# Two-layer hybrid decoder trunk on one core: 22 small TensorE products in the first layer's expert pairs, and one ScalarE eviction moved earlier in the second layer

## The chip, the core and the metric

The kernel runs on one core of a Trainium2 chip, as one launch. Five engines work in it side by side: TensorE (PE in the profile, with its weight loads as PEld), VectorE (DVE), ScalarE (ACT), GpSimd (POOL), and SyncE (SP), which only issues transfers. The metric is the device time of one execution in microseconds (us), the median of several runs.

## What is computed

Two layers (DEPTH = 2) over 512 tokens of width 1024, then a final RMS norm. Per layer:

```python
h = h + token_mixer(rms_norm(h, ln1_g[l]), ...)   # four mixers, each gated and projected, then w_out
h = h + hier_moe(rms_norm(h, ln2_g[l]), ...)      # top-1 group of 4, top-2 of its 8 experts
...
hdn = jax.nn.silu(xb @ w1[e]) * (xb @ w3[e])      # one expert: 1024 -> 256 -> 1024
return hdn @ w2[e]
```

All 32 experts are used in each layer, and each has 3 MB of float32 weights, so an expert stage reads 192 MB.

## The kernel before

**Engines and order.** The order of every engine's work is written by hand, one straight program per engine, with semaphores between them. A wait that stands in an engine's program holds all that follows it on that engine.

**A layer on TensorE.** First `half(q)` for q = 0 to 23: products with `w_in` for the mixers, whose weights come through a ring of four slots (`raw`, split into a high and a low part `ringH` and `ringL`, so that three fast products stand for one exact one, L619 to L621). Halves 0 to 3 are the "G" halves, one for each tile of 128 tokens; they fill PSUM banks 0 and 1 in turn. Then four `branch` passes with the gate columns, `out_half` with `w_out`, the router, and the 16 expert pairs `pair(p)` with p = 0 to 15 (`NP` = 16, `LAST` = 15, `HALVED` = 2). A pair multiplies two experts at once: `up_product` (L1053 with `xT`, 16 products of 4 instructions each), the next pair's row transposes (L1045), two transposes of the hidden rows (L1065), and the down products (L1053 with `hT`). Its weights lie in four slots (`SLOTS`); SP issues the load of a later pair when the up product that frees the slot is done (`hold` on `up_filled`, L373).

**The end of a layer on TensorE.** After pair 15 the program reads from SBUF how many further windows of 64 slots the fullest expert needs (`window_range`, two register loads, L378 and L379), and jumps over the code for them when there are none (`eng.If(own)`, L385). For these inputs there are none. Counted in the built program, the code that is jumped over has 245 instructions on TensorE. Behind it stands `combine_last` (L625, L626, L631), which adds the last two pairs' rows and the rows read back from DRAM (`yb`, four loads of 1 MB, L584) to the residual. In the first layer the second layer's norm and first halves follow; in the second layer the output.

**Instructions.** A float32 product is four instructions on TensorE (two weight loads and two passes), a fast float32r one or a transpose is two. Before the first layer's jump stand 7391 instructions of TensorE, before the second layer's jump 15063, the skipped ones included.

**Start of the second layer.** ScalarE evicts the turned, normed rows (`norm_h`, L1219), sums squares of a tile (`row_squares`, L1192), splits a weight unit (`split_h`, L1206), and evicts a "G" half with `front_out` (L1223 and L1224): the gate columns through Silu, 16 further columns by copy, and then the half's PSUM bank is free (`bank_freed`). Half 2 waits for the bank of half 0.

`keep_warm(n, b)` issues n products of `lgT` with itself into bank b that nobody reads; before, it is called only at the start of the program.

Of the kernel before, what the change touches and what calls it, by code (L numbers as in the profile page):

```python
# [5 lines left out]
L, D, S, P = 2, 1024, 512, 128  # L6
# [33 lines left out]
def w13_slot(p):  # L40

    return (p % SLOTS, p // SLOTS) if p < LAST else (0, LAST // SLOTS + 1)
# [45 lines left out]
def trunk(nc, a, out):  # L88
# [102 lines left out]
    def small(name, shape, dt=f32):  # L191
        n = int(np.prod(shape[1:])) * 4
        t = sb(name, shape, dt, at[0])
        at[0] += -(-n // 32) * 32
        return t
# [5 lines left out]
    lgT = small("lgT", [P, P])  # L201
# [53 lines left out]
    def bank(b, n=512):  # L255
        return ps[:, b * 512:b * 512 + n]

    A = [2, 3, 4, 5, 6, 7]
# [90 lines left out]
    def front(ring, c0=0, c1=2):  # L349
        return ring[:].rearrange("p r n -> p (r n)")[:, c0 * FRONT // 2:c1 * FRONT // 2]  # L350
# [20 lines left out]
    def hold(eng, s, value):  # L371

        eng.wait_ge(s, value).then_inc(held, 1)  # L373
# [240 lines left out]
    def _(pe):  # L614
        mm = nc.tensor.matmul
# [7 lines left out]
        def token_rows(x, y, first, last):  # L623
            t, cc = x // 2, slice(x % 2 * 512, (x % 2 + 1) * 512)
            mm(bank(SUM_BANKS[x]), tok_of[y][:, tmc(t)], yH[y][:, cc], start=first, stop=False, skip_group_check=True)  # L625
            return mm(bank(SUM_BANKS[x]), tok_of[y][:, tmc(t)], yL[y][:, cc], start=False, stop=last, skip_group_check=True)  # L626
# [3 lines left out]
            pe.wait_ge(y_back[t].h, y_back[t].at(lay, 16))  # L630
            mm(bank(SUM_BANKS[x]), ident, yb[t][:, 1, cc], start=False, stop=True, skip_group_check=True).then_inc(sum_filled.h, 1)  # L631

        def keep_warm(n, b):

            for _ in range(n):
                mm(bank(b, P), lgT[:], lgT[:], start=True, stop=True)

        def spread_gain(b):

            for c in range(2):  # L640
                last = mm(bank(b + c), one_row, gain_row[:, c * 512:(c + 1) * 512], start=True, stop=True)
            last.then_inc(gain_ready.h, 1)
# [7 lines left out]
        for lay in range(L):  # L650
# [375 lines left out]
            def tile_counts():  # L1026
                mm(bank(A[5])[:, P:P + NE], ones, taken[:], start=True, stop=True, skip_group_check=True).then_inc(counts_filled.h, 1)
# [11 lines left out]
            def list_weights(rhs):  # L1039
                return list_product(lambda x: rhs[:, x].rearrange("p a e -> p (a e)"), 384, 2 * NP)  # L1040
# [15 lines left out]
            def up_product(b, x_t_, s, k0=0, k1=KD):  # L1056

                for k in range(k0, k1):
                    w = [w13[s][x][:].rearrange("p m (k n) -> p m k n", k=KD)[:, :, k, :] for x in range(2)]
                    last = two_experts(bank(b).rearrange("p (m n) -> p m n", m=2), x_t_[:, k * P:(k + 1) * P], w, k == 0, k == KD - 1)  # L1060
                return last

            def transpose_hidden():
                for k in range(2):
                    last = nc.tensor.transpose(ps[:, A[4] * 512 + k * P:A[4] * 512 + (k + 1) * P],  # L1065
                                               hid[:].rearrange("p (q k) -> p k q", k=2)[:, k, :], ident)
                return last

            def down_half(p, c):
                for k in range(2):  # L1070
                    w = [w2[(2 * p + x) % W2_SLOTS][:, k, c * 512:(c + 1) * 512] for x in range(2)]
                    last = two_experts(bank(A[c]), hT[:, k, :], w, k == 0, k == 1)
                return last

            def pair_rows(p):

                pe.wait_ge(rows_in[p % 3].h, rows_in[p % 3].at(lay, 16 * (p // 3 + 1)))
                transpose_rows(xg[p % 3]).then_inc(x_turned.h, 1)
# [29 lines left out]
            def pair(p):  # L1108
                s, n = w13_slot(p)
                pe.wait_ge(x_copied_a.h, x_copied_a.at(lay, p + 1))  # L1110
                if p:
                    pe.wait_ge(x_copied_d.h, x_copied_d.at(lay, p + 1))
                if p == LAST:
                    pe.wait_ge(hidden_ready.h, hidden_ready.at(lay, 3))
                    pe.wait_ge(g1_in.h, g1_in.at(lay, 16))
                    spread_gain(A[2])
                if p == 0:
                    pe.wait_ge(w13_in[s].h, w13_in[s].at(lay, 64 * (n + 1)))
                    up_product(0, xT, s, 0, 4)
                    pe.wait_ge(x_copied_d.h, x_copied_d.at(lay, 1))  # L1120
                    up_product(0, xT, s, 4, 8).then_inc(up_filled.h, 1)
                    tile_counts()
                    pe.wait_ge(list_weights_ready.h, list_weights_ready.at(lay, 1))
                    list_weights(w_rhs).then_inc(list_weights_filled.h, 1)
                elif p < NP - HALVED:
                    pe.wait_ge(w13_in[s].h, w13_in[s].at(lay, 64 * (n + 1)))
                    up_product(0, xT, s).then_inc(up_filled.h, 1)
                else:
                    for c in range(2):
                        pe.wait_ge(w13_half_in[p - NP + HALVED][c].h, w13_half_in[p - NP + HALVED][c].at(lay, 64))  # L1130
                        last = up_product(0, xT, s, 4 * c, 4 * c + 4)
                    last.then_inc(up_filled.h, 1)
                if p + 1 < NP:
                    pair_rows(p + 1)
                else:
                    hold(pe, last_low.h, last_low.at(lay, 1))
                    hold(pe, tokens_ready.h, tokens_ready.at(lay, 1))
                    for x in range(2):
                        token_rows(x, 0, True, False)
                pe.wait_ge(hidden_ready.h, hidden_ready.at(lay, p + 1))  # L1140
                transpose_hidden().then_inc(hidden_turned.h, 1)
                pe.wait_ge(hidden_copied.h, hidden_copied.at(lay, p + 1))
                pe.wait_ge(w2_in[p % 3].h, w2_in[p % 3].at(lay, 32 * (p // 3 + 1)))
                for c in range(2):
                    last = down_half(p, c)
                    if p == LAST:
                        last.then_inc(last_down.h, 1)
                if p < LAST:
                    last.then_inc(down_filled.h, 1)

            for p in range(NP):
                pair(p)
# [32 lines left out]
    def _(act):  # L1185
# [8 lines left out]
        for lay in range(L):  # L1194
# [13 lines left out]
            def bank_full(q):  # L1208
                act.wait_ge(bank_filled.h, bank_filled.at(lay, q + 1))
# [5 lines left out]
            def norm_h(t):  # L1215
                b = NORM_BANKS[t]
                for c in range(2):
                    act.wait_ge(rows_turned.h, rows_turned.at(lay, 2 * t + c + 1))
                    fn(uH[:, 4 * c:4 * c + 4, tmc(t)], bank(b + c).rearrange("p (k n) -> p k n", k=4), ACT.Copy).then_inc(rows_high.h, 1)  # L1219

            def front_out(q):
                bank_full(q)
                fn(sr[:, q, :], bank(q % 2, 256), ACT.Silu)  # L1223
                fn(rank_in[:, q, 0:16], bank(q % 2)[:, 256:272], ACT.Copy).then_inc(bank_freed[q % 2].h, 1)  # L1224

            def row_squares(t):
                if lay == 0:
                    act.wait_ge(x_in[t].h, 16)
                else:
                    act.wait_ge(sum_added.h, sum_added.at(lay, 2 * t - 6))  # L1230
                squares(lay, t, junk)

            row_squares(0)
            if lay == 0:
                act.wait_ge(gain_ready.h, 1)
                fn(g1[:, 0:512], bank(6), ACT.Copy).then_inc(gain_ready.h, 1)
                act.wait_ge(cst_in.h, 32)
                fn(front(ringH, 0, 1), front(raw, 0, 1), ACT.Copy).then_inc(front_high.h, 1)
                row_squares(1)
                norm_h(0)  # L1240
                act.wait_ge(w_in_slot[0].h, w_in_slot[0].at(0, 16))
                fn(front(ringH, 1, 2), front(raw, 1, 2), ACT.Copy).then_inc(unit_high.h, 1)
                row_squares(2)
                norm_h(1)
                row_squares(3)
                front_out(0)
                norm_h(2)
                norm_h(3)
                front_out(1)
                split_h(2)  # L1250
            else:
                norm_h(0)
                row_squares(1)
                row_squares(2)
                norm_h(1)
                norm_h(2)
                row_squares(3)
                split_h(2)
                front_out(0)
                norm_h(3)  # L1260
                front_out(1)
            act.wait_ge(squares_summed.h, squares_summed.at(lay, NT))
# [1017 lines left out]
```

## Time and profile before

| | |
|---|---|
| runs | 1411.76, 1414.33, 1414.54 us; median 1414.33 |
| the profiled execution | 1411.23 us, its span 1409.4 us |
| TensorE busy | 1347.3 us, 96% of the span |
| mean granted TensorE clock | 0.985 of full speed |
| chain that ended last | PE 76%, DMA 10%, DVE 4%, SP's queue 4%, ACT 3%, "issue" 1% |
| DMA in the expert stages | 400 to 421 GB/s, engines all busy |

The span runs from the first to the last instruction; the execution's own time is 1.8 us longer. The chain follows the work back from the last instruction, at each step to what released it. "issue" in it is time in which an engine waited for nothing that the profile shows. [...]

### The profile page before, as it was taken

The numbers are of one execution on the slowest core, as the hardware profiler recorded it, in microseconds if no ns is written. First come the engines' busy times: TensorE is split into PE (matmuls) and PEld (weight loads), VectorE is DVE, ScalarE is ACT, GpSimd is POOL, SyncE is SP. The second block draws the span as 40 slices with busy tenths as digits, with TensorE's granted clock in tenths as the row PEclk, the third lists the DMA queues.
The fourth block names the chain that finished last, engine by engine and source line by source line (L and its number), as shares of the span: only waits on it lengthen the run. The fifth ranks groups of instructions, "written<-read, shape, count | busy, mean of one in ns | idle before, by whom it ended". The sixth has DMA issues, their size and how long they took to land.

```text
span 1409.4 us, 18412 instructions
## 1 busy us (share of the span) xinstructions
PE 1347.3 (96%) x7300; PEld 923.0 (65%) x7300; DVE 453.7 (32%) x991; ACT 453.4 (32%) x838; POOL 489.1 (35%) x239
## 2 busy tenths in 40 slices
PE   9999999999999999898899999999999999989896
PEld 8788777888887533333488887778888874333333
DVE  5424754101324321111325247540014152111124
ACT  5423577222332211111353237752233321111111
POOL 4625333556550111110145453345656311111101
PEclk9999999999999999999999999999999999999998
DMA  8513221325388999999962232223433989999995
GB/s 279 182 61 112 91 62 53 111 75 172 95 292 321 400 420 419 419 421 415 363 220 75 90 98 76 75 76 96 151 113 136 322 324 412 420 421 420 418 414 209
DMA packets 134069, 328.65 MB, mean 233 GB/s; under 512 B 16600, under 2 KB 96616, under 8 KB 111454
## 3 DMA queue, kind: packets, MB, share of 16 engines
q1 hardware_dynamic: 125342, 311.75, 59.1%
q0 software_dynamic: 8640, 15.69, 2.9%
q8 instruction: 60, 0.98, 0.3%
q14 instruction: 27, 0.22, 0.1%
HBM read 309.63 MB, written 33.55 MB: 243 GB/s over the span
## 4 chain that ended last, share of the span: by engine, by line
PE 76%; DMA 10%; DVE 4%; SPq 4%; ACT 3%; issue 1%; POOL 1%; DVEq 0%; POOLq 0%; ACTq 0%
PE ps L619 17%; PE ps L621 16%; PE ps L620 16%; PE ps L1053 15%; DMA w<-in_w 10%; SPq L511 4%; PE ps L849 1%; PE ps L856 1%; PE ps L835 1%; DVE bT L1717 1%; PE ps L1045 1%; POOL ringL L1514 1%; PE ps L1065 1%; PE ps L946 1%; PE ps L625 1%
## 5 line engine op out<-in xcount | busy, mean ns | idle before, releaser
L619 PE MATMUL ps<-uH,ringH 128*128 128x512 f32 x688 | 269.4, 392 | 0.0
L621 PE MATMUL ps<-uH,ringL 128*128 128x512 f32 x688 | 267.8, 389 | 0.0
L620 PE MATMUL ps<-uL,ringH 128*128 128x512 f32 x688 | 267.8, 389 | 0.0
L1053 PE MATMUL ps<-w,xT 128*64 128x512 f32 x1024 | 227.5, 596 | 6.7 <-DMA w<-in_w 5.9
L1053 PEld LDWEIGHTS ps<-w,xT 128*64 128x64 f32 x1024 | 76.3, 138 | 152.0 <-issue 146.5
L1514 POOL TENSOR_TENSOR ringL<-raw,ringH 128x2048 fp32r<-128x2048 f32 x28 | 129.6, 4634 | 101.4 <-ACT ringH L1206 101.4
L1053 PE MATMUL ps<-w,hT 128*64 128x512 f32 x512 | 125.5, 635 | 30.6 <-DMA w<-in_w 18.3
L1562 POOL TENSOR_TENSOR ringL<-raw,ringH 128x2048 fp32r<-128x2048 f32 x32 | 147.3, 4602 | 4.5 <-ACT ringH L1362 4.5
L619 PEld LDWEIGHTS ps<-uH,ringH 128*128 128x128 f32 x688 | 129.1, 188 | 27.9 <-issue 0.7
L621 PEld LDWEIGHTS ps<-uH,ringL 128*128 128x128 f32 x688 | 129.2, 188 | 26.9
L620 PEld LDWEIGHTS ps<-uL,ringH 128*128 128x128 f32 x688 | 129.2, 188 | 26.4
L1593 POOL DMA_INDIRECT y_dram<-yy,toks x28 | 28.3, 1009 | 310.2 <-DVE yy L2095 299.6
L1454 ACT ACTIVATE silu<-ps,slot_w 128x256 f32<-128x256 f32 x32 | 15.1, 473 | 329.1 <-PE ps L1053 313.0
L1565 POOL TENSOR_TENSOR merged<-merged,term 128x512 f32<-128x512 f32 x48 | 65.4, 1362 | 128.9 <-DVE term L1897 128.9
L1366 ACT ACTIVATE sig<-ps 128x512 f32<-128x512 f32 x64 | 38.3, 598 | 219.5 <-PE ps L621 219.4
L1897 DVE TENSOR_TENSOR term<-sig,ps 128x512 f32<-128x512 f32 x48 | 33.0, 688 | 233.7 <-PE ps L621 173.3
L1053 PEld LDWEIGHTS ps<-w,hT 128*64 128x64 f32 x512 | 37.4, 144 | 96.5 <-issue 79.2
L2095 DVE SCALAR_TENSOR_TENSOR yy<-xg,first_choice,ps 128x512 f32<-128x512 f32 x56 | 39.4, 745 | 136.9 <-PE ps L1053 136.9
L1560 POOL TENSOR_TENSOR bL<-braw,bH 128x512 fp32r<-128x512 f32 x32 | 42.2, 1320 | 118.2 <-ACT bH L1359 118.2
L619 PE MATMUL ps<-ringH,uH 128*128 128x512 f32 (+1 forms) x192 | 70.8, 369 | 1.8 <-ACT lgT L1224 1.1
L2049 DVE SCALAR_TENSOR_TENSOR hid<-silu,slot_w,ps 128x256 f32<-128x256 f32 x32 | 15.1, 473 | 177.3 <-ACT silu L1454 177.3
L621 PE MATMUL ps<-ringH,uL 128*128 128x512 f32 (+1 forms) x192 | 68.8, 359 | 0.0
(306 smaller groups left out, 1993.9 us busy)
## 6 DMA issues: line engine op xcount, KB each, us to landing
w<-in_w SPq DMA_DIRECT2D x176, 1024.0 KB, 17.8
raw<-in_w_in SPq DMA_DIRECT2D x52, 1024.0 KB, 5.3
w<-in_w SPq DMA_DIRECT2D x32, 512.0 KB, 18.3
raw<-in_w_out SPq DMA_DIRECT2D x8, 1024.0 KB, 5.5
yb<-y_dram SPq DMA_DIRECT2D x8, 1024.0 KB, 15.9
braw<-in_w_branch SPq DMA_DIRECT2D x24, 256.0 KB, 4.5
h_dram<-hs SPq DMA_DIRECT2D x2, 2048.0 KB, 9.8
y_dram<-attT SPq DMA_DIRECT2D x8, 512.0 KB, 10.5
```

The lines of the kernel that those rows point to most:

```text
L511: sp.dma_start(w13[s][x][:, m, c * 1024:(c + 1) * 1024], src).then_inc(w13_half_in[p - NP + HALVED][c].h, 16)
L619: mm(o, h, rh, start=first, stop=False)
L620: mm(o, h, rl_, start=False, stop=False)
L621: return mm(o, l, rh, start=False, stop=last)
L1053: ins = mm(o[r], lhs[:, r], rhs[x], start=first, stop=last, skip_group_check=True)
L1366: fn(sig[:, j % 2, :], bank(b), ACT.Sigmoid).then_inc(bank_freed[b].h, 1)
L1514: gp_.tensor_tensor(ringL[:, s, :], raw[:, s, :], ringH[:, s, :].bitcast(f32), ALU.subtract).then_inc(unit_low.h, 1)
L1560: gp_.tensor_tensor(bL[x][:], braw[x][:], bH[x][:].bitcast(f32), ALU.subtract).then_inc(branch_low.h, 1)
L1562: gp_.tensor_tensor(ringL[:, s, :], raw[:, s, :], ringH[:, s, :].bitcast(f32), ALU.subtract).then_inc(unit_low.h, 1)
L1565: gp_.tensor_tensor(merged[:, :, j, :], merged[:, :, j, :], by_tile(term[:, j % 2, :]), ALU.add).then_inc(term_added.h, 1)
L1897: v.tensor_tensor(term[:, j % 2, :], sig[:, j % 2, :], bank(A[5]), ALU.mult).then_inc(term_ready.h, 1)
L2095: last = v.scalar_tensor_tensor(yy[:, cc], xg[p % 3][:, cc], first_choice[:, p:p + 1], bank(A[c]), ALU.mult, ALU.add)
```

## The change

```diff
-        def keep_warm(n, b):
+        def keep_warm(n, b, cols=P):
 
             for _ in range(n):
-                mm(bank(b, P), lgT[:], lgT[:], start=True, stop=True)
+                mm(bank(b, cols), lgT[:], lgT[:, 0:cols], start=True, stop=True)
...
                 elif p < NP - HALVED:
+                    if lay == 0 and p > 2:
+                        keep_warm(2, A[5], P // 4)
                     pe.wait_ge(w13_in[s].h, w13_in[s].at(lay, 64 * (n + 1)))
                     up_product(0, xT, s).then_inc(up_filled.h, 1)
...
                 row_squares(1)
                 row_squares(2)
                 norm_h(1)
+                front_out(0)
                 norm_h(2)
                 row_squares(3)
                 split_h(2)
-                front_out(0)
                 norm_h(3)
                 front_out(1)
```

In the first layer, pairs 3 to 13 now issue two products of 128 by 32 columns into PSUM bank 7 ahead of the wait for their weights: 11 pairs, 22 products, 88 instructions of TensorE. Everything that TensorE does later stands 88 instructions further on: the first layer's jump is instruction 7479 instead of 7391, the second layer's 15151 instead of 15063. On TensorE, at the head of pair 3 (`hT` marks the pair before's down products, `xT` this pair's up products):

```order
 L1053 MATMUL ps<-w_4_70,hT 64x512
 L1053 MATMUL ps<-w_0_66,hT 64x512
+L636 MATMUL ps<-lgT 128x32 x2
 L1053 MATMUL ps<-w_30_64,xT 64x512
 L1053 MATMUL ps<-w_31_65,xT 64x512
```

The two products stand between the last down product of pair 2 and the first up product of pair 3; the same piece stands at ten more pairs.

On ScalarE, at the start of the second layer (`junk` is a sum of squares, `uH` turned rows, `ringH` a weight unit, `sr` and `lgT` a half's gate and rank columns), before:

```order
L1219 ACTIVATE uH<-ps 128x4x128 x2
L1192 ACTIVATE junk,ss<-hs 128x1024 x2
L1219 ACTIVATE uH<-ps 128x4x128 x4
L1192 ACTIVATE junk,ss<-hs 128x1024
L1206 ACTIVATE ringH<-raw 128x2048
L1223 ACTIVATE sr<-ps 128x256
L1224 ACTIVATE lgT<-ps 128x16
L1219 ACTIVATE uH<-ps 128x4x128 x2
```

and now (two lines of text were added further up, so L1221 is L1219 of before, and so on):

```order
L1221 ACTIVATE uH<-ps 128x4x128 x2
L1194 ACTIVATE junk,ss<-hs 128x1024 x2
L1221 ACTIVATE uH<-ps 128x4x128 x2
L1225 ACTIVATE sr<-ps 128x256
L1226 ACTIVATE lgT<-ps 128x16
L1221 ACTIVATE uH<-ps 128x4x128 x2
L1194 ACTIVATE junk,ss<-hs 128x1024
L1208 ACTIVATE ringH<-raw 128x2048
```

The eviction of half 0 has moved ahead of the turned rows of tile 2, a sum of squares and a weight split.

## Rows read from the trace of the kernel before

**Rows 1.** Stretches, first layer's pairs: us, busy PE, PEld, DVE, ACT, POOL, clock, DMA, GB/s.
```profile
500.00:510.00 10.00, 9.52 (x48) 3.78 (x46) 2.54 (x5) 1.89 (x6) 0.81 (x1) 1.00 1.02 418
...
640.00:650.00 10.00, 6.60 (x26) 2.09 (x24) 1.40 (x2) 0.55 (x3) 2.02 (x2) 0.83 1.01 418
```
**Rows 2.** Chain of waits, end of the first layer: start us, us, what.
```profile
687.85 0.43 PE ps L1053 x2
688.28 2.10 issue
690.37 0.47 PE ps L625
691.99 0.86 PE ps L631 x2
```
**Rows 3.** Chain of waits, end of the second layer.
```profile
1378.63 0.49 PE ps L1065 x2
...
1379.58 3.65 PE ps L1053 x16
1383.23 4.36 issue
1387.59 0.76 PE ps L625
1388.35 0.43 PE ps L626
...
1396.72 0.23 PE ps L626
1396.95 1.73 PE ps L631 x4
```
**Rows 4.** DMA queues of the whole run: packets, MB, share of 16 engines.
```profile
q8 instruction: 60, 0.98, 0.3%
```
**Rows 5.** Stretch in the second layer's branch stage.
```profile
1020.69:1049.16 28.47, 28.47 (x127) 23.60 (x126) 2.80 (x5) 7.04 (x8) 16.87 (x9) 1.00 0.29 93
```
**Rows 6.** DMA queues of the stretch 662 to 687.3 us.
```profile
q1 hardware_dynamic: 2861, 10.15, 100.8%
q0 software_dynamic: 144, 0.24, 2.5%
q14 instruction: 1, 0.01, 0.1%
```
**Rows 7.** DMA queues of the stretch 687.3 to 689 us.
```profile
q8 instruction: 1, 0.02, 4.1%
```
**Rows 8.** DMA queues of the stretch 1384.6 to 1386 us.
```profile
q8 instruction: 1, 0.02, 4.9%
```
**Rows 9.** Timeline of TensorE: the first up products of pair 15, both layers.
```profile
675.17 1.08 PE L1053 MATMUL ps<-w,xT 128*64 128x512 f32 x4
...
1369.11 3.65 PE L1053 MATMUL ps<-w,xT 128*64 128x512 f32 x16
```
**Rows 10.** Timeline, all engines, ends of both layers.
```profile
688.95 0.69 DVE L2074 TENSOR_TENSOR yL<-ps,yH 128x512 fp32r<-128x512 f32 x1 [1.02 <-ACT yH L1467]
...
1383.91 0.69 DVE L2074 TENSOR_TENSOR yL<-ps,yH 128x512 fp32r<-128x512 f32 x1 [0.79 <-ACT yH L1467]
```
**Rows 11.** Loads of `yb`: SP's timeline, and the tile's time from issue to landing.
```profile
673.44 8.47 SPq L584 DMA_DIRECT2D yb<-y_dram  x4
...
DMA to landing us min/median/max: 11.7/15.9/20.1
```
**Rows 12.** Stretches behind the two stalls.
```profile
690.00:692.00 2.00, 1.63 (x7) 1.40 (x8) 0.00 (x0) 0.00 (x0) 1.90 (x1) 1.00 1.00 418
...
1388.00:1390.00 2.00, 2.00 (x6) 1.52 (x6) 0.00 (x0) 0.00 (x0) 0.00 (x0) 0.50 0.03 8
```
**Rows 13.** Waits of TensorE, 466 to 700 us; then the chain's eight-transpose group.
```profile
PE ps L1053 <- DMA w<-in_w: 11.8, 5, 3.4
...
716.57 0.87 PE ps L660 x8
```
**Rows 14.** Timeline of the second layer's start, ScalarE, then TensorE.
```profile
705.85 1.09 ACT L1219 ACTIVATE uH<-ps 128x512 fp32r<-128x512 f32 x2 [1.75 <-PE ps L660]
710.29 1.09 ACT L1219 ACTIVATE uH<-ps 128x512 fp32r<-128x512 f32 x2 [3.36 <-PE ps L660]
...
714.37 0.20 ACT L1224 ACTIVATE lgT<-ps 128x16 f32<-128x16 f32 x1
...
714.82 0.36 PE L619 MATMUL ps<-ringH,uH 128*128 128x272 f32 x1 [1.11 <-ACT lgT L1224]
```

## The prediction

> **What bounds the kernel now.** I read the chain of waits first. It is TensorE nearly throughout the mixers, and the weights' transfers in the expert stages, where the DMA engines are all busy at 418 GB/s, whatever TensorE's clock does [rows 1]. Two pieces of the chain belong to neither. At the end of each layer TensorE finishes the last pair's down products and then stands still with nothing to wait for: 2.10 us in the first layer [rows 2] and 4.36 us in the second [rows 3]. Both pieces lie just behind the jump over the unused windows.
>
> So I looked at what moves code. Queue q8 carried 60 packets and 0.98 MB [rows 4], that is 16.4 KB a packet. TensorE's program has 15,389 instructions, so one packet is about 256 of them, and q8 is TensorE's program. Between two packets of an even stretch TensorE ran 127 products and 126 weight loads [rows 5], 253: a packet follows each 256 instructions. Then the stalls. From 662 to 687.3 us q8 moved nothing [rows 6]; one packet came between 687.3 and 689 [rows 7], and TensorE went on at 690.37. In the second layer one came between 1384.6 and 1386 [rows 8], and TensorE went on at 1387.59. [...]
>
> [...]
>
> **The change, part by part.** *88 instructions of shift.* [...] Both stalls go.
>
> First layer: 2.10 us. What is next there: the second half of `yL` is ready at 688.95 + 0.69 = 689.64 [rows 10], while the four token products that come first take 4 x 0.23, and the first half's two more, so TensorE asks for it at about 690.1. The first `yb` tile lands about 673.44 + 15.9 = 689.3 [rows 11] and is asked for at 689.7. Neither is late by these rows. If `yb` landed as late as 691.99, when TensorE first used it [rows 2], nothing would be gained here; I take 2.1, bounds 0 and 2.1.
>
> Second layer: 4.36 us of standing still, and what follows from it. [...] The 28 products from 1387.59 to 1396.95 took 9.36 us; at 0.23 they take 6.5. With no stall ahead of them I take the full clock, so 2.85 us more. Late next: the second half of `yL` at 1383.91 + 0.69 = 1384.60 [rows 10], asked for at 1383.23 + 6 x 0.23 = 1384.61; I take off 0.2. The last `yb` tiles are used behind all 28 products, from 1389.9 on, and DMA was nearly silent from 1388 on [rows 12]. Sum 7.0 us, bounds 4.2 (the clock falls all the same) and 7.2.
>
> *22 products.* No row shows a product of 32 columns. Eight transposes, passes of 128 columns each, take 0.87 us [rows 13], 0.109 a pass. A product is two passes, a pair has four: at most 0.44 us, and 0.11 if a pass goes with its columns; over 11 pairs 1.2 to 4.8 us. They stand ahead of a wait for weights that TensorE has anyway, 11.8 us in that stage [rows 13], and the transfers don't pause. SP issues a slot's load when its up product is done, at most 0.44 us later now, into a full queue. I take 0 on the path; uncovered, 4.8.
>
> *front_out(0).* Half 2 stood 1.11 us waiting for the bank that `front_out(0)` frees at 714.57 [rows 14]. Moved, it runs behind the turned rows of tile 1 at 705.85 + 1.09, in ScalarE's idle 3.36 us before those of tile 2 [rows 14], and half 0 is filled before tile 1 is turned, so ScalarE waits for nothing new. Its 0.5 us are covered by that idle time; without that cover they would delay tile 2. POOL's split and the tile 3 rows keep their time. The gain is 1.1 us, bounds 0.6 and 1.1.
>
> **Sum.** 2.1 + 1.1 + 7.0 = 10.2 us, all on the chain: the second layer's expert stage starts when TensorE gets there, so the first two gains reach the end. Against the profiled execution 1411.23 - 10.2 = 1401.0. The median of the runs shown lies 3.1 above that execution, and from it the sum is 1404.1. Two of three runs lie up there. I take **1403**.
>
> **Rivals.** [...] 8%.
>
> *The packet is a bystander.* If the jump costs its 2 to 4 us wherever it stands, only `front_out` is left: 1410.1, or 1413.2 from the median, no change to speak of. For it: the two stalls differ twofold although the program is the same; against it, TensorE goes on about 3 us behind a packet both times [rows 2, 3, 7, 8], in the first layer after 25 us without one [rows 6]. 12%. [...]
>
> *The clock falls anyway* in the second layer's end: 2.85 us less gained, 1403.9 to 1406.9. TensorE still idles there for the hidden rows and `yL`. 11%.
>
> **How the numbers follow.** The forecast has 69%. Its own range is 1399.5 (the profiled execution with 1.5 us of scatter) to 1408 (the products uncovered by 4.8). With the falling clock, which lies inside, that is 80%; I give **1399.5 to 1409**. Within 0.2% means 2.8 us, about what a measurement of this kernel tells from no change. Faster: 69 + 11 = 80%; same: 12%; slower: 8%.
>
> **What would show it.** In the profile after, the chain has no "issue" piece of over 0.5 us at either layer's end; the packets of q8 that came between 687.3 and 689 and between 1384.6 and 1386 come some 10 us ahead of the jump; `combine_last` in the second layer runs at a clock of 1.00 with 0.23 us a product; half 2 doesn't wait for L1226; DMA stays at 418 GB/s through the pairs. I am wrong if "issue" pieces of 2 us or more stay behind the jump, or if the up products of pairs 3 to 13 enter the chain in place of the weights.

## The result, and the profile after

The changed kernel takes 1403.34 us (median of 4 executions, 1402.83 to 1404.69) against 1413.37 us of the kernel before (4 executions, 1411.76 to 1414.54): a ratio of 0.9934 with a 95% interval of 0.9922 to 0.9946, 10.0 us less. The forecast was 1403.0 us, in a range of 1399.5 to 1409. The profiled execution took 1403.59 us, its span 1401.8 us.

The chain of waits at the end of the first layer, from the last up products of pair 15 on (start us, us, what):

```profile
681.25 3.65 PE ps L1053 x16
...
686.98 3.65 PE ps L1053 x16
690.63 0.43 PE ps L625
...
692.22 0.94 PE ps L631 x2
```

The end of the second layer, same columns:

```profile
1378.89 3.65 PE ps L1053 x16
1382.54 0.43 PE ps L625
1382.97 0.23 PE ps L626
...
1384.13 0.39 PE ps L625
...
1389.31 1.73 PE ps L631 x4
```

Against [rows 2] and [rows 3], both "issue" pieces are gone: the first product behind the jump starts in the hundredth of a microsecond in which the down products end. In the second layer a product takes 0.23 us from the second one on (one takes 0.39), and the 28 products from 1382.54 to 1389.31 take 6.77 us, not 9.36. The stretch behind the second jump shows why (us, busy PE, PEld, DVE, ACT, POOL, granted clock, DMA share, GB/s):

```profile
1384.00:1386.00 2.00, 2.00 (x10) 1.63 (x10) 0.93 (x2) 0.00 (x0) 1.59 (x1) 1.00 0.81 328
```

The clock is 1.00, where [rows 12] have 0.50 and [rows 3] 0.43 us a product. The jump itself has a record in the trace, in TensorE's instruction stream (`PEldq`): its least, median and greatest ns over the two layers, and when it began. Before, then changed:

```profile
L385 PEldq COMPARE_BRANCH  x2: 3367/4561/5755, 686.6 to 1381.4; - x2
```

```profile
L385 PEldq COMPARE_BRANCH  x2: 333/344/355, 688.9 to 1380.6; - x2
```

Before, the jump took 3.37 and 5.76 us, and began 1.7 and 1.8 us ahead of the end of the down products: that much of it was covered. The rest, and the 0.4 us from its end to the next product, are the "issue" pieces. Now it takes 0.36 and 0.33 us, all covered. The packets of q8 that lay beside the stalls, 0.9 us ahead of the end of the down products and 1.4 behind it, now start 15.3 and 15.9 us ahead of it. DMA queues, first of the stretch 674.5 to 676.5 us, then of 1366 to 1368 us:

```profile
q8 instruction: 1, 0.02, 2.9%
```

```profile
q1 hardware_dynamic: 219, 0.80, 99.6%
q8 instruction: 1, 0.02, 2.9%
```

From 676.5 to 692 and from 1368 to 1384 us q8 moved nothing, and TensorE crossed both jumps without it. Over the whole run q8 has 60 packets, as in [rows 4].

The start of the second layer, ScalarE's timeline, then TensorE's at half 2:

```profile
706.17 1.09 ACT L1221 ACTIVATE uH<-ps 128x512 fp32r<-128x512 f32 x2 [1.75 <-PE ps L660]
707.14 0.39 ACT L1225 ACTIVATE sr<-ps 128x256 f32<-128x256 f32 x1
707.40 0.20 ACT L1226 ACTIVATE lgT<-ps 128x16 f32<-128x16 f32 x1
710.62 1.09 ACT L1221 ACTIVATE uH<-ps 128x512 fp32r<-128x512 f32 x2 [3.01 <-PE ps L660]
```

```profile
710.77 0.37 PE L619 MATMUL ps<-ringH,uH 128*128 128x272 f32 x1
...
715.39 1.03 PE L660 MATMUL ps<-cst,ut 128*128 128x128 f32 x8
716.18 0.37 PE L619 MATMUL ps<-ringH,uH 128*128 128x272 f32 x1
```

`front_out(0)` runs in idle time that was 3.36 us [rows 14] and is still 3.01, and half 1 and half 2 (from 710.77 and 716.18) follow one another with the transposes alone between them: the wait of 1.11 us is gone.

The products in the pairs, TensorE's timeline at pairs 3 and 4, and TensorE's waits from 466 to 700 us:

```profile
505.13 3.65 PE L1053 MATMUL ps<-w,hT 128*64 128x512 f32 x16 [0.47 <-ACT hT L1439]
508.71 0.63 PE L636 MATMUL ps<-lgT 128*128 128x32 f32 x4
509.28 7.09 PE L1053 MATMUL ps<-w,xT 128*64 128x512 f32 x32
```

```profile
PE ps L1053 <- DMA w<-in_w: 6.3, 3, 3.7
```

Two products take 0.57 us, the same at all eleven pairs, 6.3 us for the 22. TensorE waits 5.5 us less for weights (11.8 in [rows 13]), which fits products that fill waits. DMA stays at 419 and 418 GB/s in the two stretches of [rows 1].

**Where the 7.6 us between the two profiled spans come from.** The changed kernel's execution began worse: its first transposes start at 11.07 us, those of before at 8.85. TensorE's timeline at the program's start, before, then changed:

```profile
8.85 1.94 PE L660 MATMUL ps<-cst,ut 128*128 128x128 f32 x8 [1.33 <-DVE ut L1648]
```

```profile
5.10 3.78 PE L641 MATMUL ps<-slot_of,rows_of 1*128 1x512 f32 x4 [0.89 <-DMA slot_of<-in_ln_g]
...
11.07 1.94 PE L660 MATMUL ps<-cst,ut 128*128 128x128 f32 x8 [0.62 <-DVE ut L1650]
```

Nothing changed lies ahead of it, and the other kernels below begin near one or the other of the two times (8.8 to 9.2 or 10.5 to 11.2 us), but for the one with the products at the start. Differences of marks along the chain, before and after, in us:

| from, to | before | after | difference | forecast |
|---|---|---|---|---|
| start, first transposes | 8.85 | 11.07 | +2.2 | |
| to the last up products of layer 1 (678.90, 681.25) | 670.05 | 670.18 | +0.1 | 0 |
| to the first `yb` product (691.99, 692.22) | 13.09 | 10.97 | -2.1 | -2.1 |
| to the transposes behind half 1 (716.57, 715.55) | 24.58 | 23.33 | -1.25 | -1.1 |
| to the end of layer 2's down products (1383.23, 1382.54) | 666.66 | 666.99 | +0.3 | 0 |
| to the last `yb` products (1396.95, 1389.31) | 13.72 | 6.77 | -6.95 | -7.0 |
| to the span's end (1409.4, 1401.8) | 12.45 | 12.49 | 0.0 | |

Without the first row that is -9.9 us, and the medians differ by 10.0.

### The profile page after: what moved, and what is told of

It is laid out like the page before. It is cut to its first block, busy times and chain, and to the rows that moved or that the text cites. A ratio compares the mean times of both kernels' runs of the same rounds, so it can differ in the third digit from the quotient of the medians.

```text
span 1401.8 us, 18500 instructions
## 1 busy us (share of the span) xinstructions
PE 1352.9 (97%) x7344; PEld 923.4 (66%) x7344; DVE 447.2 (32%) x991; ACT 453.4 (32%) x838; POOL 488.9 (35%) x239
## 4 chain that ended last, share of the span: by engine, by line
PE 78%; DMA 8%; DVE 4%; SPq 4%; ACT 3%; issue 1%; POOL 1%; DVEq 0%; POOLq 0%; ACTq 0%
PE ps L619 17%; PE ps L621 16%; PE ps L1053 16%; PE ps L620 16%; DMA w<-in_w 8%; SPq L511 3%; PE ps L849 1%; PE ps L856 1%; PE ps L1045 1%; PE ps L835 1%; DVE bT L1719 1%; PE ps L1065 1%; POOL ringL L1516 1%; PE ps L946 1%; PE ps L660 1%
```

## The experiments

My theory, an estimate ahead of the runs: the stalls hang on the jump's place in the order of TensorE's instructions, counted in blocks of 256, the instructions that go with one packet of q8 [rows 4, 5]. So 88 instructions of any kind take both away, and none, or 256, leave them: with `front_out` alone 1.1 us are gained. A shift is the number of instructions by which the jump stands further on than before. Rivals: the products themselves do it, or `front_out`; and, within the theory, whether the stall shrinks with the shift or goes at a step. Every edit is against the changed kernel. Differences are of the median against that of the kernel before on the same chip, with the 95% interval of the ratio.

**`front_out` alone.**

```diff
-                    if lay == 0 and p > 2:
-                        keep_warm(2, A[5], P // 4)
```

> Only front_out(0) moved, no products, so no shift of TensorE's code. [...] Rival (ScalarE's move alone changes what meets what and the stalls go with it): no issue pieces and about 1403.

Measured: 1411.41 against 1412.23 us, ratio 0.9995 (0.9986 to 1.0004). The chain at the two ends:

```profile
689.72 2.23 issue
691.95 0.47 PE ps L625
```

```profile
1384.56 4.47 issue
1389.02 0.77 PE ps L625
```

Both stalls stay. The 0.8 us less is in line with the 1.1, but too small for this measurement.

**The products alone.**

```diff
                 norm_h(1)
-                front_out(0)
                 norm_h(2)
                 row_squares(3)
                 split_h(2)
+                front_out(0)
```

> The 22 products without the move of front_out(0). Theory (the two parts add up): both stalls gone, half 2 waits again some 1.1 us for the bank of half 0, so 1.1 us above the change and 9 us below before. Rival (front_out(0) matters more once the first layer's stall is gone): more than 2 us above the change.

Measured: 1404.59 against 1412.57 us, ratio 0.9936 (0.9923 to 0.995), 8.0 less; no "issue" piece of note at either end.

**The change again, on that chip.**

> The change itself, as the base for the other two: 10 us below before.

Measured: 1403.07 us, ratio 0.9935 (0.9922 to 0.9948), 9.5 less. The two parts, 8.0 and 0.8, add up within the noise. The change is 1.5 us below the products alone, about the size of `front_out`'s 1.1, but the intervals overlap: by the runs' times alone that part isn't shown.

**The same shift from the program's start.**

```diff
         keep_warm(2 * WARM, 5)
+        keep_warm(22, 5, P // 4)
...
-                    if lay == 0 and p > 2:
-                        keep_warm(2, A[5], P // 4)
```

> The 22 products of 32 columns stand at the program's start, beside the warming products, and none in the pairs; front_out(0) moved as in the change. Same shift of 88 instructions at both jumps. Theory (shift of the code): no issue piece at either end and the change's time, 1403.3, within 1.5 us. Rival (the products in the pairs do it, by keeping TensorE busy between waits): both stalls are back, about 1412.3.

Measured: 1410.81 against 1412.23 us, ratio 0.999 (0.998 to 1.0). By the time alone the rival has won; the profile says otherwise. The ends of both layers, then the program's start:

```profile
695.14 3.65 PE ps L1054 x16
698.79 0.43 PE ps L625
```

```profile
1385.99 3.65 PE ps L1054 x16
1389.64 0.43 PE ps L625
```

```profile
1.28 12.15 PE L636 MATMUL ps<-lgT 128*128 128x128 f32 x56 [1.28 <-DVE windows L1645]
```

Both stalls are gone, as the theory has it. But the 12 passes that took 2.93 us at the start of the changed kernel are 56 that take 12.15, and the first transposes start at 19.34 us: 8.3 later than in the changed kernel. I had placed the products where nothing covers them. The 22 cost 9.2 us there, 0.42 each where the pairs have 0.285 (the start runs at a slower pace, see the last section), and that ate the gain.

**A shift by a whole block.**

```diff
-                    if lay == 0 and p > 2:
-                        keep_warm(2, A[5], P // 4)
+                    if lay == 0 and p > 5:
+                        keep_warm(8, A[5], P // 4)
```

> 64 products instead of 22 in the first layer's pairs (8 each in pairs 6 to 13), so a shift of exactly 256 instructions; front_out(0) moved. [...]

Measured: 1413.52 against 1412.23 us, ratio 1.0015 (1.0005 to 1.0024). The two ends, and q8 over the run:

```profile
692.10 1.93 issue
694.03 0.47 PE ps L625
```

```profile
1384.87 2.65 issue
1387.52 0.47 PE ps L625
```

```profile
q8 instruction: 61, 1.00, 0.3%
```

Three times the products, and both stalls are back: a shift by 256 leaves what no shift leaves, so by this run the place counts modulo 256. 256 more instructions are one more packet, 61 and not 60. The second piece is 1.7 us shorter than the 4.36 of before, in an execution that is the fastest of the twelve. The median lies 2.1 above `front_out` alone, and the profiles show where: from the first transposes to the start of pair 15's down products in the first layer (10.84 to 688.45 us) this kernel takes 677.6 us, `front_out` alone 675.6 (10.48 to 686.07). TensorE has hardly a wait for weights left there, 1.8 us against 13.3, so the products are no longer covered. From 466 to 705 us:

```profile
PE ps L1053 <- DMA w<-in_w: 1.8, 1, 1.8
```

**The second layer's jump alone.**

```diff
-                    if lay == 0 and p > 2:
+                    if lay == 1 and p > 2:
```

> The 22 products stand in pairs 3 to 13 of the second layer instead of the first; front_out(0) moved. The first layer's jump stands where it stood before, the second's is shifted by 88. Theory: the first stall stays (issue piece of 2 to 3.5 us), the second goes with its half clock: 7.0 + 1.1 us gained, 1405.3, so 2.1 us above the changed kernel. If the first stall is hidden anyway (by yb or by the weights' stream) then 1403.3. Rival (packet a bystander): 1412.3.

Measured: 1406.19 against 1412.23 us, ratio 0.9958 (0.9945 to 0.997), 6.0 less. The first layer's end, with the stall, and the second's, without:

```profile
691.14 2.32 issue
693.46 0.47 PE ps L625
```

```profile
1384.10 3.65 PE ps L1053 x16
1387.75 0.43 PE ps L625
```

Each jump is its own case. It is 2 us less than the 8.1 of the parts. A part of that may lie behind the first layer's stall: in the profiled execution, the slowest of six, the granted clock was 0.63 there from 693.5 to 698 us, and two `yb` products took 1.71 us, not 0.86. Whether the other five had it was not seen.

**88 waits in place of the products.**

```diff
-                        keep_warm(2, A[5], P // 4)
+                        for _ in range(8):
+                            hold(pe, s_init.h, 3)
```

> In place of the 22 products, 88 waits on a semaphore that has long been reached, 8 each in pairs 3 to 13 of the first layer; front_out(0) moved. The same 88 instructions of shift, and no product added. Theory (position of the jump): no issue piece at either end, the jump's own record short (about 0.35 us as in the change, not 3.4 and 5.8), 10 us below before. Rival (what counts is the additional work or heat of TensorE, or the bank that it writes): both stalls are back, 1 us below before.

Measured: 1402.15 against 1413.67 us, ratio 0.9923 (0.9909 to 0.9936), 11.5 less. No "issue" piece at either end, and the jump's record is as short as in the change:

```profile
L385 PEldq COMPARE_BRANCH  x2: 333/344/355, 686.5 to 1377.2; - x2
```

TensorE does no added work here, so the code's place alone brings what the products brought. From the change this kernel can't be told apart: the intervals of the two ratios overlap.

**Smaller shifts.** 4, 8, 14 and 10 products, by the pairs from which they stand. My theory for the first three, an estimate, was that the stalls shrink as the shift grows; the rival is a step.

```diff
-                    if lay == 0 and p > 2:
+                    if lay == 0 and p > 11:
```

> Only 4 products, in pairs 12 and 13, so 16 instructions of shift; front_out(0) moved. [...] Rival (all or nothing, a threshold in the position): the pieces are 2.1 and 4.4, 1 us below before, or both are gone and 10 below.

> 8 products, in pairs 10 to 13, so 32 instructions of shift; front_out(0) moved. [...] Rival (threshold): 4.4 and 2.1, or both gone.

> 14 products, in pairs 7 to 13, so 56 instructions of shift; front_out(0) moved. [...] Rival (threshold): 4.4 and 2.1, or both gone.

> 10 products, in pairs 9 to 13, so 40 instructions of shift, between 32 (stalls of 2.4 and 2.0 us) and 56 (none); front_out(0) moved. Gradual theory: pieces of about 1 us in both layers, 8 us below before. Step theory (q8's packet comes either about 3 us behind the start of the down products or ahead of them by 5 us and more, with nothing between): either 2 to 2.4 us in both layers and 7 us below before, or no piece at all and 10 us below.

(`p > 9`, `p > 6` and `p > 8` in the last three.) Measured: 16 instructions 6.8 us less (ratio 0.9954, 0.9939 to 0.9969), 32 7.0 less (0.9955, 0.9939 to 0.997), 56 10.8 less (0.9922, 0.9907 to 0.9938), and 40 5.4 less (0.996, 0.9947 to 0.9973). The ends with a shift of 32:

```profile
688.87 2.36 issue
691.22 0.47 PE ps L625
```

```profile
1382.70 2.00 issue
1384.70 0.47 PE ps L625
```

and of 56:

```profile
690.88 0.43 PE ps L625
```

```profile
1382.04 0.43 PE ps L625
```

The table puts the ends side by side: when q8's packet started, as the trace has it, against the end of the down products, and when TensorE went on, against that packet.

| shift | layer | packet against end of down products | "issue" piece | restart behind the packet |
|---|---|---|---|---|
| 0 (before) | 1 | 0.9 us ahead | 2.10 | 3.0 |
| 0 (before) | 2 | 1.4 behind | 4.36 | 2.9 |
| 0 (`front_out` alone) | 1 / 2 | 0.8 ahead / 1.5 behind | 2.23 / 4.47 | 3.0 / 3.0 |
| 0 (second layer's jump alone) | 1 | 0.7 ahead | 2.32 | 3.0 |
| 256 | 1 / 2 | 1.0 / 0.3 ahead | 1.93 / 2.65 | 2.9 / 2.9 |
| 16 | 1 / 2 | 0.7 / 0.8 ahead | 2.25 / 2.14 | 3.0 / 2.9 |
| 32 | 1 / 2 | 0.7 / 0.9 ahead | 2.36 / 2.00 | 3.0 / 2.9 |
| 40 | 1 / 2 | 6.5 / 6.2 ahead | none | |
| 56 | 1 / 2 | 11.0 / 10.3 ahead | none | |
| 88 (the change) | 1 / 2 | 15.3 / 15.9 ahead | none | |

TensorE goes on 2.9 to 3.0 us behind the packet wherever it stalls, so the piece is that less the packet's lead. In the first layer the lead doesn't grow with the shift up to 32 instructions, where it is under a microsecond; in the second it goes from 1.4 or 1.5 us behind to 0.8 ahead with the first 16 and hardly further. At 40 it is over 6 us in both. That is the step theory. At 40 the kernel seems to sit on the step: its eight executions spread from 1402.16 to 1409.66 us, the six of the change on that chip from 1402.36 to 1405.99, and its median, 5.4 less than before, is nearer to the kernels with stalls. But twelve executions of the whole block spread by 6.8 us, and the one profiled here is the fastest and has no stall; that the slower ones have one was not seen.

## Why the prediction was right, and where it wasn't

*What moved code.* Right: a packet of q8 follows 256 instructions (15,389 in 60 packets, 61 packets with 256 more), TensorE goes on 2.9 to 3.0 us behind it where it stalls, and a shift by one whole block leaves both stalls. The rival in which the packet is a bystander and the jump costs its time wherever it stands falls with the 88 waits, where the jump takes 0.33 and 0.36 us, and with the whole block, where it takes 3.22 and 4.05. The kernel didn't get slower either (8%): in every profile from a shift of 40 on TensorE goes on with no packet between the jump and its next product. At eleven ends of layers it stood still, for 1.9 to 4.5 us each.

*The two stalls and the clock.* -2.1 was -2.1; -7.0 was -6.95, the wait for the second half of `yL` costing 0.39 - 0.23 = 0.16 us at 1384.13, forecast at 0.2. A full clock behind no stall was taken without a row for it and came out so: 1.00 from 1384 to 1386 us, and 6.77 us for the 28 products in place of 9.36, 2.6 less where the forecast has 2.85.

*88 instructions.* That they take both stalls away was right, but it was the author's estimate: no row and no run shows where in its block the jump stands, or a time that its code needs from there. The profiles show both stalls gone with shifts of 40, 56 and 88, and both there with 16, 32 and 256. That a stall shrinks as the shift grows was wrong: in the first layer 2.10, 2.25 and 2.36 us with 0, 16 and 32. The packet comes either late, 2.7 to 3.0 us behind the start of pair 15's down products in eight of the eleven stalls (3.4 in the whole block's second layer, 5.1 in the second layer of the two kernels with no shift), or more than 6 us ahead of their end. The same delay stands at pairs without a jump. Before, TensorE and q8, at pair 14's start of down products (the packet in 659.5 to 661 us, 659.9 in the trace):

```profile
657.09 3.22 PE L1053 MATMUL ps<-w,hT 128*64 128x512 f32 x14 [0.47 <-ACT hT L1437]
```

```profile
q8 instruction: 1, 0.02, 4.5%
```

2.8 us again, with no jump near: a packet can come so late without one. The thirteen kept traces have it so often. From the start of the first pair's down products to the end of the last one's, over both layers, they have 185 packets of q8. None starts in the first 2.55 us behind the start of a pair's down products, where the wait for the hidden rows `hT` ends, and 35 start 2.56 to 3.04 us behind one, 27 of these at pairs without a jump; spread evenly, some 36 would have come in the first 2.55 us (416 such starts in 5486 us). The two that came 5.1 us behind the down products' start came 3.3 and 3.5 us behind the start of the jump's record. What holds a late packet back no run tried, so the step is measured and not explained.

88 instructions were enough because the step lies between 32 and 40, which I did not know: that part was luck.

*The products.* Free, as forecast, but the bound was mis-sized. I took at most 0.44 us for a pair; two products take 0.57 beside the expert stream and 0.84 at the slower pace of the program's start, so uncovered the 22 cost 6.3 to 9.2 us and not 4.8. The cover, 11.8 us of waits for weights, was larger than either, and the stream's row in the table moved by 0.1 us. The 88 waits tell the same: instructions with no products are as fast. The 64 products of the whole block show the end of the cover.

*`front_out(0)`.* -1.25 in the profile for -1.1.

*The base.* 1403 was set between the sum from the profiled execution, 1401.0, and that from the median, 1404.1, by a choice and not by a working; that it came within 0.3 us is luck. Of the 2.2 us between 8.85 and 11.07 at the program's start, either may come in any execution.

## What to carry to other kernels

Where an engine stands still for nothing, just behind a taken jump, look at how long the jump's own record is (3.2 to 5.9 us in the stalls here, under 0.4 without), for the instruction queue's packet, and whether it starts about 3 us ahead of the restart, as at all eleven stalls here. Then try another place of the jump: in the profiles here the stalls are gone with shifts of 40 to 88 instructions, and there with 16, 32 and 256. Products and waits shifted it alike; they should stand where a wait already covers them, and the shift should go well past the step, 56 or 88 instructions here and not 40. And judge such a shift at the stalls themselves: the same 88 instructions at the program's start removed both stalls and gave the gain back 680 us earlier.

## What the runs showed of the hardware that was not expected

- The packet's time has two values and little between them: at the most 1.0 us ahead of the end of the down products (or up to 1.5 behind it), or 6 us and more ahead, for a difference of 8 instructions (32 against 40). With 32, DMA moved 418 GB/s about the packets (688 to 689 and 1381 to 1383 us); with 40, 410 and 421 (676 to 684 and 1366 to 1375).
- The granted clock behind a stall doesn't go by the stall's length alone. In the second layer it fell to 0.50 behind 2.65, 4.36 and 4.47 us of standing still and was 1.00 behind 2.00 and 2.14; in the first layer it was 0.57 and 0.63 in the mean of some 4 us behind 2.23 and 2.32, and 1.00 behind 1.93, 2.10, 2.25 and 2.36.
- The first 11 us scatter by 2.2 us for the same code: the four products of the gain row take 1.98 us in the profiled execution before and 3.78 in the one after. My estimate is that the clock was granted at 0.50 there, and at 1.00 before. The changed kernel's first eight transposes, from 11.07 us, take 1.94 us, as long as those of before at a granted 0.50, and eight of them take 1.04 further on, from 15.54 us; the changed kernel's trace has no record of the granted clock ahead of 13.94 us, and its views print 1.00 there. Before, the stretch of the first transposes:

```profile
8.85:10.50 1.65, 1.65 (x8) 1.65 (x9) 1.29 (x1) 1.41 (x4) 0.00 (x0) 0.50 1.07 414
```
